# Second-choice y rows read with an addition, and the head of each layer reordered

## The edit

GpSimd's reads of y rows move ahead of the next layer's parameters. For every tile but the first, the second choice's rows are read with an addition into the buffer that holds the first choice's rows, after those have landed; VectorE no longer adds the two for these tiles. On VectorE the former `summed` is split in `weighted` and `summed`, and the order of the first tiles is written out. TensorE transposes tiles 0 and 1 before the loop, tile 1 into two other banks of PSUM (`front_ps`). Transposes of the identity that nobody reads (`awake`) are put ahead of several of TensorE's waits. ScalarE's order changes and its square root table is loaded earlier in layer 1. The gain of the keys' first 64 columns is multiplied into the queries' gain by GpSimd, so that VectorE multiplies fewer columns in `head_norms`.

```diff
+        def front_ps(t):
+            return ps.rearrange("p a b -> p (a b)")[:, 5 * 512:7 * 512] if t == 1 else psb(0)
...
         def bank(i):
...
+            def awake(b, n):
...
+                for _ in range(n):
+                    pe.transpose(bank(b)[:, 256:256 + P], ident[:, :], ident[:, :])
...
             def half_turn(h, pair):
...
                     pe.wait_ge(S("h_tok"), at("h_tok", l, t + 1))
-                    if t:
-                        pe.wait_ge(S("hT_tile"), at("hT_tile", l, t))
+                    if t >= 2:
+                        pe.wait_ge(S("hT_tile"), at("hT_tile", l, 1 if t == 2 else t))
                     for k in range(KD):
-                        last = pe.transpose(psb(0)[:, k * P:(k + 1) * P], htok[t % 2][:, k * P:(k + 1) * P], ident[:, :])
+                        last = pe.transpose(front_ps(t)[:, k * P:(k + 1) * P], htok[t % 2][:, k * P:(k + 1) * P], ident[:, :])
                     last.then_inc(S("h_tr"), 1)
...
                 if l:
+                    pe.wait_ge(S("x_new"), at("x_new", l - 1, 1))
+                    awake(3, 30)
                     rows_up(0)
+                    awake(3, 20)
+                rows_up(1)
+                awake(3, 30)
                 for i in range(AT + 1):
-                    if i + 1 < AT:
+                    if 2 <= i + 1 < AT:
                         rows_up(i + 1)
...
+                awake(3, 45)
                 pe.wait_ge(S("route"), at("route", l, 1))
...
                 nb = expert_blocks(W(l))
+                awake(3, 55)
                 pe.wait_ge(S("route"), at("route", l, 2))
...
+                awake(3, 60)
                 pe.wait_ge(S("route"), at("route", l, 4))
...
                     for k in range(KD):
-                        o = psb(0)[:, k * P:(k + 1) * P]
+                        o = front_ps(t)[:, k * P:(k + 1) * P]
                         last = act_f(o, o, ACT.Identity, scale=scale1[:, v, k:k + 1], bias=shift1[:, v, k:k + 1])
...
                     act.wait_ge(S("h_aff"), at("h_aff", l, t + 1))
-                    act_f(hH[:, :, t * P:(t + 1) * P], psb(0).rearrange("p (k t) -> p k t", k=KD), ACT.Copy).then_inc(S("hT_hi"), 1)
+                    act_f(hH[:, :, t * P:(t + 1) * P], front_ps(t).rearrange("p (k t) -> p k t", k=KD), ACT.Copy).then_inc(S("hT_hi"), 1)
...
                         projection_hi(i)
-                for i in range(-3 if l else -1, AT + 2):
+                    act_f(srt[:, 2 * AT - 1:2 * AT], ident[:, 0:1], ACT.Sqrt)
+                    for t in range(2):
+                        squares(t)
+                        root(t)
+                for i in range(-1, AT + 2):
                     if 0 <= i + 1 < AT:
                         modulated(i + 1)
+                    if 0 <= i + 1 < AT:
+                        modulated_hi(i + 1)
                     if 0 <= i - 2 < AT:
                         head_roots(i - 2)
-                    if 0 <= i + 1 < AT:
-                        modulated_hi(i + 1)
-                    if (0 if l else 2) <= i + 2 < AT:
-                        squares(i + 2)
                     if 0 <= i - 1 < AT:
                         latent_rows(i - 1)
+                    if 2 <= i + 2 < AT:
+                        squares(i + 2)
                     if 0 <= i < AT:
...
                         queries_out(i - 1)
-                    if (0 if l else 2) <= i + 2 < AT:
+                    if 2 <= i + 2 < AT:
                         root(i + 2)
...
-                def summed(t, m):
+                def weighted(t, m):
...
                     dve.wait_ge(S(f"yg{p}"), at(f"yg{p}", m, 32 * YTURN[t]))
-                    link(tt(y0, y0, y1, ALU.add))
+                    if t == 0:
+                        link(tt(y0, y0, y1, ALU.add))
                     link(tt(y0, y0, grow[:, v, :], ALU.mult))
-                    tt(x_t[:, t, :], x_t[:, t, :], y0, ALU.add).then_inc(S("x_new"), 1)
...
+                def summed(t):
...
+                    tt(x_t[:, t, :], x_t[:, t, :], yg[YPAIR[t]][0], ALU.add).then_inc(S("x_new"), 1)
...
                     dve.wait_ge(S("hT_hi"), at("hT_hi", l, t + 1))
-                    tt(hL[:, :, tok], psb(0).rearrange("p (k t) -> p k t", k=KD), hH[:, :, tok].bitcast(F32), ALU.subtract)\
+                    tt(hL[:, :, tok], front_ps(t).rearrange("p (k t) -> p k t", k=KD), hH[:, :, tok].bitcast(F32), ALU.subtract)\
                         .then_inc(S("hT_tile"), 1)
...
                     link(dve.reciprocal(rsq[t % 2][:, 0:n], rsq[t % 2][:, 0:n]))
-                    r = raw[t % RB].rearrange("p s h e -> p (s h) e")[:, 0:n, :]
-                    link(tt(r, r, rsq[t % 2][:, 0:n, None].to_broadcast([P, n, QK]), ALU.mult))
-                    for s in range(n // H):
-                        last = tt(qk[:, t, s], raw[t % RB][:, s], g_qk[:, s:s + 1, :].to_broadcast([P, H, QK]), ALU.mult)
+                    of_head = [rsq[t % 2][:, s * H:(s + 1) * H, None].to_broadcast([P, H, QK]) for s in range(2)]
+                    link(tt(qk[:, t, 0], raw[t % RB][:, 0], of_head[0], ALU.mult))
+                    kr = qk[:, t, 0, :, NOPE:QK]
+                    if n > H:
+                        tt(raw[t % RB][:, 1], raw[t % RB][:, 1], of_head[1], ALU.mult)
+                    last = tt(kr, kr, g_qk[:, 0:1, NOPE:QK].to_broadcast([P, H, ROPE]), ALU.mult)
+                    if n > H:
+                        link(last)
+                        last = tt(qk[:, t, 1], raw[t % RB][:, 1], g_qk[:, 1:2, :].to_broadcast([P, H, QK]), ALU.mult)
                     last.then_inc(S("t_gain"), 1)
...
                     mod_columns()
-                for i in range(-3 if l else -1, AT + 2):
+                    weighted(0, l - 1)
+                    summed(0)
+                    weighted(1, l - 1)
+                    mean_eps(0)
+                    summed(1)
+                    normed(0)
+                    weighted(2, l - 1)
+                    mean_eps(1)
+                    summed(2)
+                    normed(1)
+                for i in range(-1, AT + 2):
                     if 0 <= i - 2 < AT:
                         head_squares(i - 2)
+                        if l and i == 2:
+                            weighted(AT - 1, l - 1)
+                            summed(AT - 1)
                         head_norms(i - 2)
...
                         modulated_lo(i + 1)
-                    if (0 if l else 2) <= i + 2 < AT:
+                    if 2 <= i + 2 < AT:
                         mean_eps(i + 2)
...
                         latent_eps(i)
-                    if (0 if l else 2) <= i + 2 < AT:
+                    if 2 <= i + 2 < AT:
                         normed(i + 2)
...
                         small_norms(i)
-                    if l and i + 3 < AT:
-                        summed(i + 3, l - 1)
+                    if l and 0 <= i < 2:
+                        weighted(i + 3, l - 1)
+                        summed(i + 3)
...
                     for t in range(NT):
-                        summed(t, l)
+                        weighted(t, l)
+                        summed(t)
...
-                pool.tensor_scalar(g_qk[:, 1, :], g_qk[:, 1, :], SCALE, None, ALU.mult).then_inc(S("g_scaled"), 1)
+                link(pool.tensor_scalar(g_qk[:, 1, :], g_qk[:, 1, :], SCALE, None, ALU.mult))
+                pool.tensor_tensor(g_qk[:, 1, 0:NOPE], g_qk[:, 1, 0:NOPE], g_qk[:, 0, 0:NOPE], ALU.mult).then_inc(S("g_scaled"), 1)
...
                     scatter(b, b % 2)
+                for j in range(2):
+                    pool.wait_ge(S(f"y_st{j}"), at(f"y_st{j}", l, 16 * ((nb + 1 - j) // 2)))
...
+                def fetch(t, k):
...
+                    p, o = YPAIR[t], k * YROWS + t * P
+                    src = y_rows[l][o:o + P, :]
+                    if k and t:
+                        pool.wait_ge(S(f"yg{p}"), at(f"yg{p}", l, 32 * YTURN[t] - 16))
+                        pool.dma_start(yg[p][0], src, accum_op=ALU.add).then_inc(S(f"yg{p}"), 16)
+                    else:
+                        pool.dma_start(yg[p][k], src).then_inc(S(f"yg{p}"), 16)
...
+                fetch(0, 0)
+                fetch(0, 1)
+                for t in (1, 2):
+                    fetch(t, 0)
+                for t in (1, 2):
+                    fetch(t, 1)
                 if l + 1 < DEPTH:
                     parameters(l + 1)
...
-                for j in range(2):
-                    pool.wait_ge(S(f"y_st{j}"), at(f"y_st{j}", l, 16 * ((nb + 1 - j) // 2)))
...
-                for t in range(NT):
-                    p = YPAIR[t]
-                    if t >= 3:
-                        pool.wait_ge(S("x_new"), at("x_new", l, t - YPAIR[:t][::-1].index(p)))
+                for t in range(3, NT):
+                    pool.wait_ge(S("x_new"), at("x_new", l, t - YPAIR[:t][::-1].index(YPAIR[t])))
                     for k in range(2):
-                        o = k * YROWS + t * P
```

(2 more changed lines are left out.)

## The program it belongs to

```python
# norm and modulation at the head of a layer
h = modulate(rms_norm(x, norm1_g[i]), m[:, 0], m[:, 1])
p = h @ w_in[i]
k_c, v_c = mla_keys_values(pc, ...)        # per head: k = rms_norm(k, k_norm_g); q = rms_norm(q, q_norm_g)
...
h2 = modulate(rms_norm(x, norm2_g[i]), m[:, 3], m[:, 4])
x = x + m[:, 5] * grouped_moe(h2, ...)     # each token: the weighted outputs of its two experts, added
```

## Where the time went without the edit

| what | before |
|---|---|
| median of 3 runs | 2396.21 us |
| profiled execution, its time | 2398.87 us |
| profiled execution, its span | 2397.1 us |
| TensorE matmul busy | 2098.9 us (88%) |
| VectorE busy | 1379.0 us (58%) |
| ScalarE busy | 993.3 us (41%) |
| GpSimd busy | 367.8 us (15%) |
| TensorE's granted clock, 1040 to 1095 us (routing, layer 0) | 0.66 of full |
| same, 1400 to 1485 us (head of layer 1) | 0.82 of full |

### One profiled run, no edit

How to read it: one execution, slowest core, us unless ns; L and a number is a source line. 1 busy time by engine, 2 the same in 40 slices (tenths; PEclk the granted TensorE clock), 3 DMA queues, 4 the chain that set the end, 5 groups by cost and what they waited for, 6 DMA issues and landing times.

```text
span 2397.1 us, 27863 instructions
## 1 busy us (share of the span) xinstructions
PE 2098.9 (88%) x10243; PEld 1687.2 (70%) x10243; DVE 1379.0 (58%) x1486; ACT 993.3 (41%) x1289; POOL 367.8 (15%) x398
## 2 busy tenths in 40 slices
PE   4879999899979999967999846999899989859994
PEld 2656787788768887856878634568788767748883
DVE  2655545756765433266888657553334454459895
ACT  3645412211211122225878655452322222338883
POOL 3200000000000001002555413000000000005453
PEclk7979999999989999977999967899999999879997
DMA  7020044444654232119999551102323343259994
GB/s 270 1 62 1 18 145 121 122 119 128 189 168 145 58 119 81 35 73 332 386 362 380 187 196 36 42 1 75 101 75 101 97 119 102 87 206 364 371 376 154
DMA packets 247396, 359.96 MB, mean 150 GB/s; under 512 B 22529, under 2 KB 180481, under 8 KB 245761
## 3 DMA queue, kind: packets, MB, share of 16 engines
q1 hardware_dynamic: 219776, 297.65, 38.1%
q0 software_dynamic: 22336, 42.07, 5.2%
q10 hardware_dynamic: 5184, 18.88, 2.0%
HBM read 354.23 MB, written 36.78 MB: 163 GB/s over the span
## 4 chain that ended last, share of the span: by engine, by line
PE 73%; DVE 10%; DMA 7%; ACT 5%; issue 4%; SPq 1%; POOL 0%; ACTq 0%; DVEq 0%; POOLq 0%
PE ps L636 32%; PE ps L626 17%; PE ps L638 8%; PE ps L849 3%; DMA RING<-in_moe_w 3%; DMA MGZ<-in_mod_w 2%; PE ps L1023 2%; PE ps L711 1%; PE ps L808 1%; PE ps L833 1%; PE ps L834 1%; PE ps L835 1%; DVE WS L1669 1%; PE ps L990 1%; PE ps L797 1%
## 5 line engine op out<-in xcount | busy, mean ns | idle before, releaser
L636 PE MATMUL ps<-HTH,WS 128*128 128x512 f32 x1664 | 585.9, 399 | 30.4 <-DVE WS L1669 12.2
L636 PEld LDWEIGHTS ps<-HTH,WS 128*128 128x128 f32 x1664 | 315.8, 190 | 109.1 <-issue 15.2
L636 PE MATMUL ps<-HTL,WS 128*128 128x512 f32 x832 | 329.6, 396 | 0.0
L626 PE MATMUL ps<-HTH,MGH 128*128 128x512 f32 x1000 | 281.7, 405 | 11.5 <-DVE MGH L2027 11.3
L1249 ACT ACTIVATE WS<-RAWB 128x1024 fp32r<-128x1024 f32 (+1 forms) x128 | 162.7, 1272 | 288.3 <-PE ps L638 95.9
L1669 DVE TENSOR_TENSOR WS<-RAWB,WS 128x1024 fp32r<-128x1024 f32 (+1 forms) x128 | 190.6, 1489 | 153.4 <-ACT WS L1249 153.1
L626 PE MATMUL ps<-HTL,MGH 128*128 128x512 f32 x800 | 231.6, 402 | 9.4 <-DVE HTL L2037 9.4
L638 PE MATMUL ps<-HTH,WS 128*128 128x256 f32 x832 | 235.3, 283 | 0.0
L626 PEld LDWEIGHTS ps<-HTH,MGH 128*128 128x128 f32 x1000 | 189.5, 194 | 53.8 <-DVE MGH L2027 7.7
L1464 ACT ACTIVATE HTH<-RING 128x2048 fp32r<-128x2048 f32 x100 | 191.1, 1911 | 77.5 <-DMA RING<-in_moe_w 59.4
L636 PE MATMUL ps<-BRH,WS 128*128 128x512 f32 x512 | 183.0, 396 | 17.3 <-DVE BRL L1815 13.7
(11 more groups left out here) (329 smaller groups left out, 3697.9 us busy)
## 6 DMA issues: line engine op xcount, KB each, us to landing
RING<-in_moe_w SPq DMA_DIRECT2D x300, 512.0 KB
RAWB<-in_w_in SPq DMA_DIRECT2D x112, 512.0 KB, 4.3
MGZ<-in_mod_w SPq DMA_DIRECT2D x80, 512.0 KB, 4.1
RAWB<-in_w_branch SPq DMA_DIRECT2D x64, 256.0 KB, 4.8
MGZ<-y_rows POOLq DMA_DIRECT2D x20, 512.0 KB, 6.5
RAWB<-in_w_o SPq DMA_DIRECT2D x16, 512.0 KB, 3.7
HTF<-in_mod_w SPq DMA_DIRECT2D x6, 1024.0 KB
h_rows<-BR ACTq DMA_DIRECT2D x10, 512.0 KB, 2.6
```

What stands on the lines that cost most here:

```text
L626: last = mm(out, a, b, start=(first and i == 0), stop=(stop and i == 2))
L636: last = mm(psb(pair)[:, 0:SEQ], a[:, k0 + k, :], b[:, k, 0:SEQ], start=go, stop=end)
```

## Measured

Change in run time: -0.29%.

The changed kernel took 2390.48 us (median of 20 runs, 2381.8 to 2398.87), the kernel before 2396.67 us beside it (20 runs, 2391.97 to 2403.54). The ratio is 0.9971, with a 95% interval of 0.9962 to 0.9981: a gain of about 6.9 us (2396.67 x 0.0029).

The account below looks back on a forecast made before the run. It took TensorE to wait on a chain of small steps, with VectorE then pacing the tiles. The terms summed as 2396.2 - 9 - 7.5 - 1 + 5, about 2384 us, range 2375 to 2393.

Parts of the forecast that it names:

- -9 us at the head of layer 1: Head of layer 1: 9 us saved, from earlier y reads, less VectorE work, tiles transposed ahead and TensorE's higher clock.
- -7.5 us in the two routings: Routing of both layers: 7.5 us saved, about 3.8 us in each, by idle transposes put into TensorE's waits.
- -1 us at the head of layer 0: Front of layer 0: perhaps 1 us saved.
- +5 us at the end: End of the kernel: 5 us lost, as the fourth tile's second read starts only when its first has landed.
- 3.8 us a layer: Routing: added transposes should halve the matmuls after the waits, about 3.8 us in each layer with the rank matmuls.
- the shorter matmuls shorten the way ahead of the expert weights' loads: Routing: the about 3.8 us saved in each layer was claimed to lie ahead of the expert weights' loads.
- 4 us for the wait that the accumulating read brings: Head of layer 1: VectorE waits for tile 1's accumulating read before normalising tile 0, giving back about 4 us.
- 7 us from VectorE, the tiles ahead and the clock: Head of layer 1: VectorE's omitted steps, both first tiles transposed ahead and TensorE's higher clock add about 7 us.
- the first addition about 6 us earlier: Head of layer 1: y reads issued ahead of the parameters bring the first addition about 6 us earlier.
- one more landing of 5.5 us less one addition: End of the kernel: the fourth tile's second read adds a landing of about 5.5 us, less one addition: 5 us lost.
- The way to slower: Head of layer 1, end and routing: accumulating reads take twice as long, added transposes overrun their waits; slower given 0.07.
- The 2404 us named for this case: Whole kernel in the slower case: front's gain eaten, about 11 us lost at the end, routing waits overrun: about 2404 us.

## Afterwards

### Why the prediction was right in its direction and about twice too large

The prediction summed up -9 us at the head of layer 1, -7.5 us in the two routings, -1 us at the head of layer 0 and +5 us at the end: 2384 us. Measured were 2390.48 us, about half the forecast gain. The main cause of the measured gain is the idle transposes (of the identity, read by nobody), which keep TensorE at its higher clock between other engines' steps: with all of them taken out the kernel ran at 1.0000 of the time before (0.9983 to 1.0017), with them at 0.9971 (0.9962 to 0.9981). With only the routing's taken out it ran at 0.9991 (0.9979 to 1.0004), so most of the gain seems to lie in the routing, but the intervals overlap and the share isn't settled. The reordered heads of the layers end earlier too (by 2.6 and 6.4 us in the two profiled executions), and the end of the kernel, where the second reads of all tiles but the first now wait for the first reads, takes 6.4 us of that back: 29.0 us instead of 22.6. With plain reads in the last layer alone it took 24.5 us, with plain reads in both layers 23.2 us.

Three parts missed the same way: in the two profiled executions the routing gained 3.0 us less than forecast, the head of layer 1 2.6 us less, and the end lost 1.4 us more. The head of layer 0 gained 1.6 us more than forecast and makes up for a part of that, by luck.

**Routing: the clock as forecast, the way to the experts not.** The forecast was 3.8 us a layer, from matmuls that take half as long, passed on to the expert blocks. Up to the second expert block the traces of the two kernels show 4.1 us in layer 0 and only 0.4 us in layer 1. TensorE's granted clock in the routing rose from 0.55 and 0.62 of full to 0.92 and 1.00, which means 2.4 GHz for most of layer 0's and all of layer 1's instead of 1.2 GHz for most. Up to the end of placing this gave 2.3 us in layer 0 (3.8 to 3.9 us in three other traces with these transposes, in which the placing took 2.9 us instead of 4.5) and 2.6 us in layer 1. So layer 0 can have the 3.8 us; layer 1 can't, because it has only 16 placing matmuls (3.65 us before, 1.99 after), and the forecast took layer 0's 24 for both. VectorE's own 15.9 and 13.4 us of small operations between the matmuls didn't shrink.

What follows then takes most of it back. In layer 1 the first load of expert weights, the gather of the rows and the transposes of these rows, before:

```profile
2125.17 14.34 SPq L534 DMA_DIRECT2D RING<-in_moe_w  x16
...
2128.42 1.09 POOL L2259 DMA_INDIRECT BR<-h_rows,tab_i  x1 [41.46 <-DVE SG L2016]
...
2135.64 1.95 PE L1023 MATMUL ps<-ident,BR 128*128 128x128 f32 x8 [8.96 <-DMA BR<-h_rows,tab_i]
```

And after:

```profile
2106.43 14.76 SPq L537 DMA_DIRECT2D RING<-in_moe_w  x16
...
2108.01 1.09 POOL L2304 DMA_INDIRECT BR<-h_rows,tab_i  x1 [38.91 <-DVE SG L2059]
...
2116.44 1.14 PE L1038 MATMUL ps<-ident,BR 128*128 128x128 f32 x8 [3.60 <-DMA BR<-h_rows,tab_i]
```

The gather left 1.58 us behind the first weight load instead of 3.25, and its rows came 8.4 us after its issue instead of 7.2. In eight traces (before, after and six variants) the transposes of layer 1 began 10.0 to 10.6 us after the first weight load, whether the gather left early or late; in layer 0 it was 11.1 to 12.6 us. The weight loads need the block numbers from VectorE, which are ready ahead of the placing's end and came only 0.9 us earlier in layer 1 and 1.4 us in layer 0. So the step that failed is that the shorter matmuls shorten the way ahead of the expert weights' loads: the placing's part of the gain goes mostly into a longer gather. That the weight loads are what lengthens it is read from the traces; no run tries it alone. In layer 1 the first expert matmul also came 4.9 us after the gather's transposes instead of 4.3. This term is the largest part of the miss, 3.0 us.

**Head of layer 1: the sum near, the path wrong.** The forecast of 9 us rested on y reads 6 us earlier, less 4 us for the wait that the accumulating read brings, and 7 us from VectorE, the tiles ahead and the clock. Measured were 6.4 us, and 9.0 and 9.2 us in two other traces with the same code in this stage. The reads brought the first addition 3.7 us forward, not 6: GpSimd waited 5.0 us for the last scatter to land, where the forecast took the 1.4 us of the last layer, when the DMA engines were nearly idle (busy share 0.03 there, 0.84 here). And the wait for tile 1 took all of it back: tile 0 was ready 33.3 us after the last scatter (31.1 to 32.2 us in four other traces with these reads), against 31.2 before. With the parameters loaded first again, the time from the last scatter to the first head transposes was 115.4 us, against 115.3, 112.3 and 112.2 us in three traces with the reads first and 122.7 before. So the step "the first addition about 6 us earlier" failed, and the earlier reads bring between nothing and 3.2 us.

The gain comes later, most of it at tile 4. Before, VectorE alone from tile 3's low part (L1574) to tile 4's:

```profile
1441.38 1.22 DVE L1574 TENSOR_TENSOR HTL<-ps,HTH 128x1024 fp32r<-128x1024 f32 x1
...
1444.96 0.16 DVE L1567 RECIPROCAL rst<-srt 128x1 f32<-128x1 f32 x1 [2.22 <-ACT srt L1124]
...
1447.01 1.22 DVE L1555 TENSOR_TENSOR MGZ<-MGZ 128x1024 f32<-128x1024 f32 x1
1448.26 1.23 DVE L1556 TENSOR_TENSOR MGZ<-MGZ 128x1024 f32<-128x1024 f32 x1
1449.52 1.23 DVE L1557 TENSOR_TENSOR X<-X,MGZ 128x1024 f32<-128x1024 f32 x1
...
1454.21 2.24 DVE L1616 TENSOR_TENSOR X<-X,T 128x1536 f32<-128x1536 f32 x1
1456.48 2.77 DVE L1618 TENSOR_TENSOR MGZ<-X,BR 128x768 f32<-128x768 f32 x2
1459.18 1.21 DVE L1574 TENSOR_TENSOR HTL<-ps,HTH 128x1024 fp32r<-128x1024 f32 x1
```

And after:

```profile
1427.64 1.22 DVE L1598 TENSOR_TENSOR HTL<-ps,HTH 128x1024 fp32r<-128x1024 f32 x1
...
1436.16 0.25 DVE L1638 RECIPROCAL T<-T 128x16 f32<-128x16 f32 x1 [2.16 <-ACT T L1208]
1436.45 0.96 DVE L1640 TENSOR_TENSOR MGZ<-X,T 128x768 f32<-128x768 f32 x1
...
1439.65 1.22 DVE L1598 TENSOR_TENSOR HTL<-ps,HTH 128x1024 fp32r<-128x1024 f32 x1
```

The step took 17.8 us before and 12.0 us after. Tile 5's three operations (3.7 us) are out of it, and the normalising operations, stretched to 2.24 and 2.77 us before, run at their usual length, because GpSimd, released by tile 5's addition, no longer rotates beside them. With only tile 5's addition put back at its old place the step took 14.2 us and the stretching returned, so this accounts for 2.2 of the 5.8 us; the whole head then took 117.3 us, still 5.4 us less than before. Most of the other 3.6 us are seen in that trace: VectorE waits 0.20 us for ScalarE's root where it waited 2.22 before, and the addition of the two choices (1.25 us) is gone. The prediction had counted shorter VectorE work, but neither that wait nor where tile 5's addition stands. What the remaining gain of the head owes to the tiles made ahead and what to the clock wasn't tried apart.

**Head of layer 0.** Forecast 1 us, measured 2.6 us (2.5 to 5.0 us in seven traces of the changed kernel and its variants). Without any idle transposes the same stage still gained 2.5 us, so the reordering brings it.

**End of the kernel: right, somewhat too small.** The forecast was one more landing of 5.5 us less one addition, a loss of 5 us (less 1.2 us for the addition, these terms give 4.3); from the last scatter to the end of the last addition it took 29.0 us against 22.6, a loss of 6.4 us. With plain reads in both layers it took 23.2 us, with plain reads in the last layer alone 24.5 us. The landing itself was sized well (5.5 us); missed was that tile 3's first read, issued 2.3 and 1.1 us behind the accumulating reads of tiles 1 and 2, took 8.7 us until GpSimd could issue the second (8.4 to 9.1 us in four other traces).

**The way to slower.** An accumulating read that takes twice as long as a plain one was not seen: at the end it landed in 5.5 us (5.4 to 6.4 us in the other traces with it), as the plain ones do. Nor did the idle transposes overrun their waits in the routing: in layer 0 TensorE still waited 1.79 and 1.76 us for VectorE behind the first two runs of them, and 1.08 us for the gathered rows behind the third. At the head of layer 1 the next matmuls follow the second and third run at once, so whether these runs delay them isn't shown. The 2404 us named for this case are less than the parts named with it: 11 us lost at the end and 1 us gained at the head of layer 0 alone give 2406 us.

### What to carry to other kernels

A read with an addition saves VectorE an operation, but it puts two landings in a row where two plain reads overlapped; use it where the tile isn't needed soon, not at the end of a kernel. Work that TensorE repeats in short bursts between other engines' steps is worth keeping at the higher clock with idle transposes, but only the bursts shrink, so count the bursts and look whether what follows waits for something else. When a stage is paced by one engine, bringing its first input forward can be worth little; look for the operation that can move into one of that engine's waits.

### What the runs showed of the hardware

An accumulating read of 512 KB from HBM into SBUF landed about as fast as a plain one: 5.5 us at the end of the kernel (5.4 to 6.4 us in four other traces) and 6.7 us at the head of layer 1, where other loads ran beside it; at the end of the kernel, tile 0's two plain reads took 5.2 to 7.4 us from the first issue to the first addition. With other reads in flight there, tile 2's accumulating read took 8.3 us and tile 3's plain one 8.7 us. The price is in the order, not in the transfer. The page "DMA: Bandwidth & Descriptors" of the Trainium skill, section "Two DMAs through the same engine are not ordered", asks that the issuing engine wait for the first transfer's semaphore before it issues a dependent one; this kernel does so, and the traces show what that costs: GpSimd stood 8.17 us ahead of the last accumulating read.

VectorE's operations on two SBUF inputs were stretched while GpSimd's rotation ran beside them (with tile 5's addition put back late, 1.44 us against 0.96 for 128x768 and 0.95 against 0.42 for 128x256). The page "SBUF — State Buffer" of the Trainium skill, section "SBUF: two separate sides", says that the two engines share a pair of ports that one of them holds for a whole instruction; the trace agrees: VectorE's operation on 128x16 at 1441.43, which takes 0.17 us in the changed kernel, took 1.21 us and ended at 1442.64, and the GpSimd instruction that had begun just before it ended at 1442.61:

```profile
1441.34 1.27 POOL L2231 TENSOR_TENSOR X<-MGZ,T 128x512 f32<-128x512 f32 x1
```

Idle transposes alone can raise the clock. With plain reads in the last layer, TensorE ran nothing but the second run of them in the routing of layer 0 from 1060.5 to 1068.3 us; its granted clock averaged 0.53 of full from 1060.5 to 1064.0 and 1.00 from there to 1068.4.
